# One ring slot of gathered expert rows against two more kept pieces of query weights

### What does this kernel compute?

```python
def peer(xn, wq, subkeys, u, v):
    q = (xt @ wq).reshape(t, PEER_HEADS, 2, PEER_DKEY // 2)
    sc = jnp.einsum('thcd,hcnd->thcn', q, subkeys)
    sv, si = lax.top_k(sc, PEER_TOPK)
    cand = (sv[:, :, 0, :, None] + sv[:, :, 1, None, :]).reshape(t, PEER_HEADS, PEER_TOPK * PEER_TOPK)
    best, bi = lax.top_k(cand, PEER_TOPK)
    ...
    gate = jax.nn.softmax(best, axis=-1).reshape(t, PEER_HEADS * PEER_TOPK)
    def chunk(args):                                  # 128 tokens
        h = jnp.einsum('td,tkd->tk', xc, u[ec])       # 128 experts of each token
        a = gc * jax.nn.gelu(h)
        return jnp.einsum('tk,tkd->td', a, v[ec])
```

### What does the change do?

The ring grows from 8 to 9 slots and not to 10 (one gathered slot is 2 x 1024 numbers in a partition). The space of the tenth slot holds two more pieces of query weights. They come into play at tile 1; the first fill of each waits until the convolution's use of the output weights is over, as gather 32 does. The plan of loads is made by the same rule as before (the piece used longest ago is replaced), now over six places; the other tiles' later gathers wait for the slot used nine gathers before.

```diff
-RING0, RING = 8, 10
+RING0, RING = 8, 9
...
-WQ_SLOTS = 4
+WQ_SLOTS, WQ_MORE = 4, 2
...
     for t in range(TILES):
+        if t == 1:
+            for slot in range(WQ_SLOTS, WQ_SLOTS + WQ_MORE):
+                holds[slot], filled[slot], replaces[slot] = None, 0, ("free", 0)
+                oldest.insert(0, slot)
         for p in range(HC):
...
-        more = w_out[:, 0:CC, :].rearrange("p (s c) d -> p s (c d)", s=RING - RING0)
+        more = w_out[:, 0:2, :].rearrange("p (s c) d -> p s (c d)", s=RING - RING0)
...
-        streamed = [sem(f"streamed{i}") for i in range(WQ_SLOTS)]
+        streamed = [sem(f"streamed{i}") for i in range(WQ_SLOTS + WQ_MORE)]
...
+        def wq_slot(k):
+
+            return stream[:, k, :] if k < WQ_SLOTS else w_out[:, k - WQ_SLOTS + 2, :]
...
-                    sp.dma_start(stream[:, slot, :], A["wq"][what]).then_inc(streamed[slot], 16)
+                    elif load[0] == "free":
+                        wait_full(sp, wide_full, WIDE[("yc", TILES - 1, 1)])
+                    sp.dma_start(wq_slot(slot), A["wq"][what]).then_inc(streamed[slot], 16)
...
-                    w = stream[:, slot, :].rearrange("p (c n) -> p c n", c=DC)
+                    w = wq_slot(slot).rearrange("p (c n) -> p c n", c=DC)
```

### What does the profiler show before the change?

How to read it: one execution, slowest core, us unless ns; L and a number is a source line. 1 busy time by engine, 2 the same in 40 slices (tenths; PEclk the granted TensorE clock), 3 DMA queues, 4 the chain that set the end, 5 groups by cost and what they waited for, 6 DMA issues and landing times.

```text
span 1619.9 us, 18903 instructions
## 1 busy us (share of the span) xinstructions
PE 1232.8 (76%) x6076; PEld 661.4 (41%) x6076; DVE 1164.7 (72%) x3213; ACT 381.1 (24%) x1115; POOL 491.4 (30%) x539
## 2 busy tenths in 40 slices
PE   5999967877777678788776787887777767777664
PEld 5867653444334234444343343444333323332221
DVE  5235687776887787877977778788877777777555
ACT  4213221122312122222122132233121211111110
POOL 1000012332333323333333333333333333333331
PEclk9999987987888788888798778899787776777777
DMA  6342269997999999999999999999999999999995
GB/s 246 99 144 104 104 215 399 396 379 313 420 412 424 423 423 409 401 412 365 421 416 423 423 421 382 380 424 409 415 424 424 423 423 423 423 423 417 416 423 230
DMA packets 89296, 593.48 MB, mean 366 GB/s; under 512 B 10480, under 2 KB 11120, under 8 KB 23280
## 3 DMA queue, kind: packets, MB, share of 16 engines
q0 software_dynamic: 73728, 536.90, 80.3%
q1 hardware_dynamic: 15472, 55.38, 9.3%
HBM read 589.10 MB, written 2.10 MB: 365 GB/s over the span
## 4 chain that ended last, share of the span: by engine, by line
PE 38%; DVE 25%; DMA 23%; issue 10%; POOL 2%; ACT 2%; SPq 0%; POOLq 0%; DVEq 0%; ACTq 0%
DMA ring<-uv_dram,idxq 17%; PE acc L1345 7%; DVE ring L1754 7%; PE wide L1314 6%; DMA w_out_sb<-uv_dram,idxq 5%; PE att_ps L1364 4%; PE acc L1099 4%; PE turn L1364 4%; PE wide L1099 3%; PE wide L1294 3%; POOL ring L836 2%; PE wide L1213 2%; PE wide L1080 1%; DVE w_out_sb L1754 1%; DVE si L1586 1%
## 5 line engine op out<-in xcount | busy, mean ns | idle before, releaser
L836 POOL DMA_INDIRECT ring<-uv_dram,idxq x416 | 391.8, 942 | 755.0 <-PE acc L1345 611.8
L1364 PE MATMUL turn<-xcat,sel 128*128 128x512 f32 x512 | 226.6, 530 | 242.0 <-DVE ph L1754 226.6
L1345 PE MATMUL acc<-ring 128*32 128x512 f32 x1664 | 320.6, 763 | 15.7 <-DVE ring L1772 15.7
L1754 DVE CUSTOM_DVE_ANT_0 ring<-ring,att_ps 128x1024 f32<-128x1024 f32 x208 | 253.4, 1218 | 98.0 <-DMA ring<-uv_dram,idxq 69.5
L1754 DVE CUSTOM_DVE_ANT_0 ring<-ring,turn 128x1024 f32<-128x1024 f32 x208 | 253.2, 1217 | 67.5 <-DMA ring<-uv_dram,idxq 41.1
L1364 PE MATMUL att_ps<-xcat,sel 128*128 128x512 f32 x512 | 232.7, 543 | 75.5 <-DVE ph L1754 74.8
L1364 PEld LDWEIGHTS turn<-xcat,sel 128*128 128x128 f32 x512 | 93.3, 227 | 419.3 <-DVE ph L1754 371.7
L1035 ACT ACTIVATE sel<-block_cols,one_row 128x128 fp32r<-128x128 f32 x512 | 194.5, 394 | 292.8 <-PE turn L1364 225.6
L1364 PEld LDWEIGHTS att_ps<-xcat,sel 128*128 128x128 f32 x512 | 99.6, 238 | 170.4 <-DVE ph L1754 143.3
L836 POOL DMA_INDIRECT w_out_sb<-uv_dram,idxq x96 | 91.1, 948 | 171.9 <-PE acc L1345 142.8
L1345 PEld LDWEIGHTS acc<-ring 128*32 128x32 f32 x1664 | 62.1, 131 | 154.0 <-issue 104.3
(11 more groups left out here) (254 smaller groups left out, 1602.0 us busy)
## 6 DMA issues: line engine op xcount, KB each, us to landing
stream<-wq_dram SPq DMA_DIRECT2D x52, 512.0 KB, 8.3
stream<-wpack_dram SPq DMA_DIRECT2D x30, 512.0 KB, 4.2
ring<-uv_dram,idxq POOLq DMA_INDIRECT x416, 12.4
w_out_sb<-w_out_dram SPq DMA_DIRECT2D x2, 2048.0 KB, 7.6
xh<-x_dram SPq DMA_DIRECT2D x4, 512.0 KB, 6.6
out_dram<-xn SPq DMA_DIRECT2D x4, 512.0 KB, 11.7
w_out_sb<-uv_dram,idxq POOLq DMA_INDIRECT x96, 12.1
subk<-subk_dram SPq DMA_DIRECT2D x1, 1024.0 KB, 9.0
```

Source lines behind the costliest of these rows:

```text
L836: nc.gpsimd.indirect_dma_start(out=slot(n, slice(0, 2 * D)), out_offset=None, in_=A["uv"], in_offset=bass.IndirectOffsetOnAxis(ap=idxq[:, ...
L1345: ins = nc.tensor.matmul(acc[32 * j:32 * j + 32, half, :], zbuf[:, at:at + 32], slot(n, slice(D + half * 512, D + (half + 1) * 512)), star ...
L1364: ins = nc.tensor.matmul(xb[n % 2][:, half, :], sel[:, n % SELS, :], xcat[:, j // 2, half * 512:(half + 1) * 512], start=True, stop=True)
L1754: v.tensor_tensor_reduce(u, u, xb[n % 2][:, :, :].rearrange("p a d -> p (a d)"), 1.0, 0.0, ALU.mult, ALU.add, ph[:, group % 2, j:j + 1]).t ...
```

### What were the times without the change?

| what | before |
|---|---|
| time, median of 3 runs | 1615.84 us (1613.91 to 1622.33) |
| the profiled execution's own time | 1621.66 us |
| its span in the profile | 1619.9 us |
| granted clock of TensorE, mean | 0.834 of full speed |
| busy: TensorE, VectorE, GpSimd, ScalarE | 1232.8, 1164.7, 491.4, 381.1 us |
| moved by DMA | 593.48 MB, mean 366 GB/s |
| of it by GpSimd's queue (gathers) | 536.90 MB |
| chain of waits, shares | TensorE 38%, VectorE 25%, DMA 23%, issue 10% |

### What did the forecast say?

Gathered rows were taken to bound the kernel where the change acts: 1615.8 us before, minus 5 for saved fetches, plus 20 for the missing slot, gives 1631 us; range 1611 to 1652 us in 8 cases of 10.

### What happened to the run time?

Change in run time: +0.8%.

The changed kernel takes 1631.96 us (median of 7 executions, 1627.42 to 1636.96) against 1620.44 us of the kernel before, measured beside it. The ratio is 1.008, with a 95% interval of 1.006 to 1.010: about 12 us slower.

What follows compares the result with a forecast made beforehand.

Steps and rivals of the forecast that it cites:

- the missing ring slot: Gather ring with nine slots: one gather fewer in flight while GpSimd waits, so drains grow; counted as +20 us.
- four saved fetches: Query-weight loads, 52 pieces down to 48: 4 x 1.24 = 5.0 us gained in tiles 2 and 3, DMA engines nearly always full.
- the 2.47 us assumed: Transfer time of one 1.05 MB gather at 424 GB/s, taken as the stock lost with one slot fewer.
- Long top-k rounds: Rounds with top-k, where GpSimd waits 9.15 us instead of about 5: stock already runs out, drains grow by up to 2.47 us.
- 0.7 us for each of about 29 rounds of 16 gathers: Average cost assumed per top-k round, since not every round pays in full; together +20 us.
- the stretches that already ran dry: Stretches of tile 1 (349 GB/s) and tile 2 (326 GB/s): each such drain was to grow by up to 2.47 us.
- Eight slots: First 32 gathers run on eight slots and still reach 402 GB/s in one stretch, so not every round pays in full.

### Why was the prediction right, and where it was not?

The prediction was 1631 us: 1615.8 us of the kernel before, a loss of 20 us for the missing ring slot and a gain of 5 us for four saved fetches. The kernel took 1632.0 us. Part of that closeness is luck: measured beside it, the kernel before took 1620.4 us, so the forecast was 15 us more and the measured difference is 11.5. The direction and its cause were right; one term holds only in part, and the way the other was worked out does not hold.

**The cause of the slower kernel is the missing ring slot.** The prediction held that one gather less under way leaves a smaller stock while GpSimd waits, and put that at 20 us. With the ring cut to nine slots and the query pieces left at four, the kernel took 1639.5 us against 1619.5: 20.0 us. With six pieces and ten slots it took 1619.0 us, beside 1617.6 of the same kernel with four pieces: no loss. So the loss comes from the slot and not from the way the pieces are kept or when they are loaded. By the median time from issue to landing (12.4 and 10.9 us) the stock shrank by 1.5 us and not by the 2.47 us assumed.

**Long top-k rounds are where it is felt: right, but they are not the whole of it.** With VectorE's searches for the second eight of the sixteen left out in tiles 1 to 3, nine slots cost 9.9 us (1619.1 against 1609.2) instead of 20.0. In the traces the shorter searches take away what nine slots lose from gather 304 to 383 (15.1 us with full searches, 1.3 with short ones); what remains, 10.9 of 12.2 us, had arisen before gather 304. Top-k of tile 0, the remaining search steps and attention all fall there, and which of them carries it was not tried.

**The size of 20 us came out by luck: it was put together from a guess, and the spread was another.** I took 0.7 us for each of about 29 rounds of 16 gathers, and thought that the stretches that already ran dry would grow. In the changed kernel's trace they did not (gathers 160 to 223: 169.6 us before, 168.0 after), and tile 3's last 112 gathers did not either; two rounds of tile 2 that had just been covered grew by 4.1 and 3.8 us. With nine slots and four pieces the same two rounds grew by 5.8 and 3.7 us, which is 9.5 of the 22.4 us between those two traces. The rest arose mostly in tiles 0 and 1 and in the three rounds after those two; gathers 160 to 223 did take longer in that kernel, 174.0 us. So the uneven spread is shown, two just-covered rounds carry much of the loss, and whether stretches that already run dry pay as well is open.

**The 5 us for saved fetches: the reason given failed.** I counted all of it because the DMA engines are nearly always full in tiles 2 and 3. At ten slots six pieces instead of four gave no gain at all (1619.0 against 1617.6 us, 12 executions each). A stretch of 16 gathers in tile 2 took 42.0 us at 388 GB/s and also at 353, without two fetches and a store of 512 KB each. A share of 0.97 is not enough to count a saved transfer; it must be gone from a stretch whose length it sets. At nine slots the pieces were worth 7.5 us (1639.5 against 1632.0, with overlapping ranges), so in the changed kernel itself a term of this size did appear. Why it appears at nine slots and not at ten was not tried.

**Eight slots were no guide.** That the first 32 gathers run on eight slots and reach 402 GB/s made me shade the cost down. A kernel with eight slots throughout took 1692.5 us, 73 us more than with ten; one stretch at 402 GB/s said little on a whole run.

**TensorE's granted clock** was left out of the prediction. In gathers 304 to 335 it was 0.96 and 0.91 in three traces with ten slots and full searches, and 0.84 to 0.85 and 0.79 in both traces with nine. With shorter searches it was 0.88 and 0.91 with ten slots, 0.88 and 0.90 with nine. By the Trainium skill, TensorE: Matmul & The Clock Gate, Part 1, the throttled clock is the default and activity releases it. The busy times here neither bear that out nor contradict it: in gathers 304 to 319 TensorE stood idle for 7.9 us before, at 0.96, and for 6.3 us after, at 0.85. Two findings weigh against the clock as the cause of the slower kernel. Gathers 288 to 303, also with top-k, took 42.1 us at 0.84 before and 42.4 us at 0.96 after (first line before, second after; behind the five engines' busy us stand granted clock, DMA share and GB/s):

```profile
1012.56:1054.63 42.07, 35.47 (x174) 18.28 (x173) 33.39 (x93) 12.69 (x40) 14.99 (x17) 0.84 0.97 382
1009.74:1052.09 42.35, 32.81 (x190) 18.27 (x189) 34.62 (x96) 12.88 (x40) 14.98 (x17) 0.96 1.00 404
```

And the value matmuls that read the ring took 784 ns on average after and 763 before, but 790 ns in the kernel with ten slots and shorter searches, which is 8.9 us faster than the kernel before. Whether the lower clock adds to the two grown rounds is open, as no run holds it fixed.

### What carries over to other kernels?

The depth of a ring is a reserve against the longest wait for a release, and its price is a curve: here the first slot given up cost 20 us and the second 53. Before giving one away, look for the stretches in which the rate is still full but GpSimd's waits are nearly as long as the gathers under way can cover: two such rounds carried 9.5 us of the 22.4 us that the first slot cost in the traces. The average of all rounds does not show them. A saved transfer can be counted only in a stretch that is bound by transfers; compare the same stretch with and without it, cut by the count of gathers, and look which transfers have only moved to another stretch.

### What did the hardware show unexpectedly?

- The median landing time is a gauge of the queue and not of the transfer: 12.4, 10.9 to 11.0 and 10.1 us with ten, nine and eight slots, while the same 1.05 MB was moved. It also depends on the work beside it: with the shorter searches it was 13.3 us with ten slots and 11.5 with nine, and both kernels are faster than those with full searches and as many slots. The Trainium skill, DMA: Bandwidth & Descriptors, Anatomy of one DMA — SWDGE (gpsimd) path, gives a DMA from GpSimd about 2.0 us plus its bytes at 436 GB/s, by which an estimate for one gather by itself is 4.4 us; no run here shows a gather alone. At 424 GB/s a gather's bytes take 2.47 us, so the trace's 10 to 12 us are mostly time behind other transfers.
- With eight slots the DMA engines count as busy for 0.97 of a light round (gathers 480 to 495) and move 386 GB/s, where nine and ten slots give 415 and 416 GB/s at 1.00 and 1.01. A high busy share is therefore not yet the full rate.
